# Two transformer blocks on one core: earlier first decays, later second head sums, and modulation products between the passes

## The diff under test

The change does three things in the first block. On ScalarE the decays of levels 0 and 1 stand at step 6, ahead of the rounding of chunks 4 and 5, and no longer at step 7 behind it. On TensorE the second head sum of each pair (steps 31 and 39) stands behind the third pass of its chunk, and no longer ahead of that pass. And in chunks 0 to 23 `mod_step` stands behind the high products or behind the token half, and no longer at the chunk's start, ahead of the step 2s of the mixers. The programs of VectorE, GpSimd and SyncE are unchanged.

```diff
@@ ScalarE, mixers(it, at)
-                if at == DIAG_AT + 1:
+                if at == DIAG_AT:
                     decay(it, 0)
                     decay(it, 1)
@@ TensorE, mixers(it, at)
-                if at in HEAD_SUM_AT:
+                if at in HEAD_SUM_AT[::2]:
                     head_sum(it, HEAD_SUM_AT.index(at))
@@ TensorE, the loop over units and chunks
             for it in range(UNITS):
                 for s in range(OUT1):
-                    mod_step(it, s)
                     mixers(it, 2 * s)
                     if s in (GV, RV):
                         token_half(it, s, 0)
+                        mod_step(it, s)
                     elif s in (GV + 1, RV + 1):
                         token_half(it, s - 1, 1)
+                        mod_step(it, s)
                     else:
                         high_products(it, s, when=(lambda k: h_ready.after(it, k + 1)) if s == 0 else None)
                         if it and s == 0:
                             y_summed(it - 1)
+                        mod_step(it, s)
                         mixers(it, 2 * s + 1)
                         low_products(it, s)
+                        if 2 * s + 1 in HEAD_SUM_AT:
+                            head_sum(it, HEAD_SUM_AT.index(2 * s + 1))
```

## The computation

```python
def hybrid_layer(x, c_act, positions, w_mod, b_mod, pre_gain, post_gain, w_in, ...):
    mod = c_act @ w_mod + b_mod
    shift, scale, gate = jnp.split(mod[:, None, :], 3, axis=-1)
    h = rms_norm(x, pre_gain) * (1.0 + scale) + shift
    proj = h @ w_in                      # 13 parts: attention, retention, gated linear attention, gates
    ...
    a_out = sliding_window_attention(aq, ak, av, sinks) * jax.nn.silu(ag)
    r = retention(rq, rk, rv)
    r_out = rms_norm(r) * jax.nn.silu(rg)             # root mean square by head
    log_a = jax.nn.log_sigmoid(ga @ gla_gate_w + gla_gate_b) / 16.0
    g = gated_linear_attention(gq, gk, gv, log_a)     # decay = exp(b_i - b_j), b = cumsum(log_a)
    g_out = rms_norm(g, gla_norm_gain) * jax.nn.silu(gg)
    y = jnp.concatenate([a_out, r_out, g_out], axis=-1) @ w_out
    return x + gate * rms_norm(y, post_gain)
```

## Where the time went without the edit

| what | before |
|---|---|
| median time | 4101.25 us (3 runs, 4098.95 to 4106.1) |
| profiled execution, its own time | 4100.48 us |
| span in the profile | 4098.7 us, mean granted clock 0.964 |
| TensorE (PE) busy | 3759.9 us, 92% |
| VectorE (DVE) busy | 2117.6 us, 52% |
| ScalarE (ACT) busy | 1749.9 us, 43% |
| GpSimd (POOL) busy | 1780.6 us, 43% |

### Profiler output for the unedited kernel

The page is one execution under the profiler, slowest core; times in us unless marked ns, Lnnn a source line. Parts: engine busy times, 40 slices in busy tenths (PEclk is TensorE's granted clock), DMA queues, the critical chain, the costliest instruction groups (busy, mean ns, idle before and its releaser), DMA issues.

```text
span 4098.7 us, 61807 instructions
## 1 busy us (share of the span) xinstructions
PE 3759.9 (92%) x22636; PEld 3031.2 (74%) x22636; DVE 2117.6 (52%) x3220; ACT 1749.9 (43%) x2935; POOL 1780.6 (43%) x1288
## 2 busy tenths in 40 slices
PE   4999999999996899887999999999899889999997
PEld 3767777777775777656888897887677668887886
DVE  5445545446444566657324655236667564336234
ACT  3355355354353444545224453235444453334233
POOL 1443444444432422324454785454322345445544
PEclk8999999999998899998999999999999999999998
DMA  6333433433422321112233453222221122323233
GB/s 246 127 119 124 147 113 128 135 123 125 140 103 88 111 74 52 55 49 83 92 97 94 140 166 103 94 96 77 85 80 52 57 72 92 93 92 98 92 93 102
DMA packets 127207, 421.28 MB, mean 103 GB/s; under 512 B 17408, under 2 KB 19088, under 8 KB 126352
## 3 DMA queue, kind: packets, MB, share of 16 engines
q1 hardware_dynamic: 120080, 407.45, 30.2%
q10 hardware_dynamic: 6912, 10.90, 0.8%
HBM read 397.32 MB, written 6.29 MB: 98 GB/s over the span
## 4 chain that ended last, share of the span: by engine, by line
PE 53%; DVE 8%; ACT 3%; issue 2%; POOL 1%; DMA 0%; SPq 0%; ACTq 0%; DVEq 0%; POOLq 0%
PE lin L2585 28%; PE lin L2594 14%; PE lin L2839 2%; DVE tmp L2225 2%; PE bankO L2710 2%; PE bankT L2652 2%; PE lin L2615 1%; DVE x L2258 1%; DVE y L2257 1%; ACT whi L1856 1%; PE bankT L2559 1%; DVE staged L2237 1%; PE scores L2685 1%; DVE h_lo L2248 1%; POOL wlo L1837 1%
## 5 line engine op out<-in xcount | busy, mean ns | idle before, releaser
L1837 POOL TENSOR_TENSOR wlo<-late_raw,whi 128x512 fp32r<-128x512 f32 x456 | 640.7, 1428 | 821.4 <-PE lin L2594 488.1
L1837 POOL TENSOR_TENSOR wlo<-wraw,whi 128x512 fp32r<-128x512 f32 x452 | 636.7, 1433 | 741.3 <-PE lin L2594 479.8
L2585 PE MATMUL lin<-h_hi,whi 128*128 128x512 f32 (+1 forms) x1856 | 693.4, 381 | 40.2 <-ACT y L2136 14.0
L2585 PE MATMUL lin<-h_lo,whi 128*128 128x512 f32 (+1 forms) x1856 | 680.8, 374 | 0.0
L505 POOL TENSOR_TENSOR wlo<-wraw,whi 128x512 fp32r<-128x512 f32 x260 | 361.4, 1411 | 455.2 <-PE lin L1156 294.9
L2585 PE MATMUL lin<-a_hi,whi 128*128 128x512 f32 (+1 forms) x1280 | 476.0, 379 | 18.0 <-ACT tmp L2145 13.8
L2585 PE MATMUL lin<-a_lo,whi 128*128 128x512 f32 (+1 forms) x1280 | 472.2, 376 | 0.0
L1856 ACT ACTIVATE whi<-late_raw 128x1024 fp32r<-128x1024 f32 x228 | 239.2, 1057 | 533.3 <-PE lin L2585 410.7
L1856 ACT ACTIVATE whi<-wraw 128x1024 fp32r<-128x1024 f32 x226 | 237.3, 1057 | 498.7 <-PE lin L2585 415.9
L2585 PEld LDWEIGHTS lin<-h_hi,whi 128*128 128x128 f32 x1856 | 356.8, 192 | 121.2 <-issue 22.2
L2594 PE MATMUL lin<-h_hi,wlo 128*128 128x512 f32 (+1 forms) x1856 | 430.6, 375 | 1.4 <-POOL wlo L1837 1.0
(11 more groups left out here) (363 smaller groups left out, 6617.1 us busy)
## 6 DMA issues: line engine op xcount, KB each, us to landing
wraw<-in_w SPq DMA_DIRECT2D x332, 512.0 KB, 3.5
late_raw<-in_w SPq DMA_DIRECT2D x212, 512.0 KB, 3.5
mod_ring<-in_w_ada SPq DMA_DIRECT2D x96, 512.0 KB, 4.6
mod_ring<-in_w_mod SPq DMA_DIRECT2D x32, 512.0 KB, 4.9
turn<-turn SPq DMA_DIRECT2D x144, 64.0 KB, 2.0
first_ring<-in_w_mod SPq DMA_DIRECT2D x16, 512.0 KB, 17.0
wraw<-in_dft_tokens SPq DMA_DIRECT2D x16, 512.0 KB, 3.5
late_raw<-in_dft_tokens SPq DMA_DIRECT2D x16, 512.0 KB, 3.5
```

Of the source, the lines that this page charges most:

```text
L1837: last = nc.gpsimd.tensor_tensor(wlo[:, s, half], raw_chunk[r][:, half], whi[:, s, half].bitcast(F32), ALU.subtract)
L2585: last = nc.tensor.matmul(bank[s][:, 0:p.w], whi[:, s, k * P:(k + 1) * P], h[:, k, 0:p.w], start=(k == 0 and h is parts[0]), stop=False)
```

## On the chip

The kernel now needs 0.51% more time.

Measured side by side, the changed kernel took 4121.22 us (median, 4120.33 to 4125.34) and the kernel before 4102.06 us (4098.95 to 4106.1): a ratio of 1.0051, with a 95% interval of 1.004 to 1.0063, so 19 us slower.

The account below looks back on a forecast made before the run. The prediction took TensorE, almost never idle, to bound the first block, so only its gaps and the clock after them counted: 4101 - 17 (head sums) + 30 (moved products) = 4114 us, decays giving nothing, range 4098 to 4129.

Parts of the forecast that it names:

- 30 us of cost: First block, moved modulation products: 7.4 us a unit lost at chunks 0, 5, 9, 13 and 17, 30 us over four units.
- 17 us of gain: First block, second head sums behind the third pass: about 1 and 3 us a unit saved, 17 us over four units.
- Second head sums: TensorE, first block: third pass fills the wait on the first logarithm; about 1 us (first pair), 3 us (second pair) saved.
- Early decays: ScalarE, chunks 2 to 4: log sums end some 3.5 us later, decays find no work; none of 11.0 us back.
- Chunk 0: Start of each unit: modulation products, formerly in the shadow of the late h_lo, are exposed; 1.1 us a unit lost.
- ScalarE's copies: Every fourth chunk the row copy waits, later copies come late: chunks 5, 9, 13, 17 lose 2.0, 1.1, 1.1, 2.1 us.
- The other side: ScalarE's lateness absorbed, decay gap closed: 17 + 11 + 7 us saved against 4 exposed, 4070 us; faster by over 0.2%: 0.12.

## Afterwards

### Why the forecast held, and which of its terms were off

**The main cause.** The kernel became slower, 4121.22 us against 4102.06 us, because the modulation products moved behind the high products or the token half while the instructions that take their results kept their place ahead of other work on ScalarE and VectorE. These engines run in program order: ScalarE's row copy waited 136.2 us in all (7.6 us before), VectorE's columns 105.0 us (14.7 us before), and what stood behind them came late. Moved alone, the products made the kernel 39.5 us slower (4143.41 against 4103.88 us). Put back, with the rest of the change kept, it took 4059.94 us. And with the products left in their new place but both takers put behind the other work of their chunk, it took 4078.4 us, 42.8 us less than the whole change. (These two were timed beside kernels before of 4103.88 and 4102.06 us, so the difference is good to some 2 us; the first block of the traces gives 42.2 us.) The last run is what shows the cause: most of the cost is not in where TensorE does these products, it is in who waits for them. Put back late, ScalarE's copies alone gave 33.2 us and VectorE's columns alone 14.5 us. Between the kernel with the products back (4059.94 us) and the one with the late takers, 18.5 us remain that the products' place costs by itself.

**Direction and size.** The forecast was 4114 us, 13 us slower, between 4098 and 4129; 19 us came. Its sum was 30 us of cost against 17 us of gain. The runs give 39.5 us of cost for the moved products and 22.2 us of gain for the other two parts beside them (4143.41 to 4121.22 us). Both terms were too small, and half of the error cancelled, so that the total came as near as it did is partly luck. The parts also hang together: with the products back the other two gained 44 us (4059.94 against 4103.88 us), with the products moved only about 22 us.

**Second head sums.** The forecast was 17 us saved, about 1 us in the first pair of a unit and 3 us in the second. Alone they saved 15.8 us (4088.13 us), 1.1 us in the first pair and 2.7 us in the second by the traces, and their wait fell from 19.7 to 2.8 us. The mechanism and the size held. What the third pass did not fill was the 0.7 us left ahead of the first pair's sum and, in both pairs, another 0.7 us ahead of the next modulation products, which wait for the second logarithm. In the whole change these products stand later, and the turn of the probabilities waits for the normalization instead, 0.6 us each time, where 0.7 and 1.2 us were forecast.

**Early decays.** The forecast said that the log sums would be held up behind VectorE's columns and that nothing of the 11.0 us would come back. The hold-up was there: the columns waited 6.01 us in one unit, the decays' first instruction 7.37 us, and a new wait of 5.2 us came ahead of chunk 4. But "nothing" was the step that failed. The first level's wait fell to 3.6 us, so the two waits together were 8.8 us, against 11.0 us before and 15.1 us with the products moved alone. And in chunks 2 to 5 TensorE was 5.0 us earlier over the four units with the decays moved and 5.4 us later with the products moved alone, so the early decays kept some 10 us even so. With the products back they gave 18.8 us in the first block, more than the 11.0 us of wait: the matmuls behind it ran faster too, 7.3 us less of TensorE's busy time.

**Chunk 0.** The forecast was 1.1 us a unit for products that had lain in the shadow of the late h_lo. With the products moved alone the first two chunks lost 7.9 us over four units, 2.0 a unit, and 8.4 us remained with both takers late. The mechanism held and the size was twice that. The products' 1.08 us account for half. The other half is clock, as far as unit 1 shows it (granted clock 0.62 over 6 us there, 1.00 before): without the products in front, the first high pass stood 2.47, 0.89 and 0.85 us for its h_lo, and from the sixth matmul on each took 0.63 us, where it took 0.40 to 0.50 us before.

**ScalarE's copies.** Forecast by unit were 2.0 us at chunk 5, 1.1 at 9, 1.1 at 13 and 2.1 at 17; in the traces the lag grew by 2.8 (chunks 6 to 8), 1.0, 1.3 and 3.8 us. The two short ones held, and the first was 0.8 us short. The most mis-sized one is chunk 17: its wait was 2.19 us as forecast, but the forecast left out the clock. The granted clock was 1.00 over the 4 us with the gap and 0.66 over the 5 us behind it, and the third pass took 3.43 us instead of 2.11 us. The forecast had counted such stretches for the gaps that go, 1.7 us each, and not for the gaps that come. The clock is one of two levels, 1.2 or 2.4 GHz, so 0.66 is a mix of both. The page "TensorE: Matmul & The Clock Gate" of the Trainium skill, section "What's actually happening", also has two levels, the lower one for an engine that was idle; the slow pass right behind the gap fits that, though the clock did not fall behind every such gap (below).

**The other side.** The strongest way to a faster kernel, 4070 us with the lateness absorbed, did not come. With both takers late, so that little of the lateness reached TensorE, the time was 4078.4 us.

### What to carry to other kernels

When an instruction moves later on the producing engine, look at every engine that takes its result and ask what stands behind that taking in its program; here 0.60 us of copy and 0.17 us of columns, each at the head of a chunk, cost over 40 us by what stood behind them. Move the takers with the producer, or leave the producer. And price a new gap on TensorE with the slow stretch behind it, as for a gap that is taken away; both are possible losses and not sure ones.

### What the runs showed of the hardware that was not expected

The length of a gap on TensorE did not decide whether the granted clock fell behind it. The gap of 2.19 us ahead of the values products of chunk 17 stood in all four units, behind a stretch in which TensorE was fully busy. In the whole change the clock over the next 5 us was 0.66 or 0.67 each time, and the third pass took 3.44, 3.43, 2.82 and 2.75 us. With VectorE's columns late the same gap stood in the same four places, and the third pass took 2.11 us in three of them and 2.66 us in one. Unit 1 of that kernel, and then two rows of the kernel before:

```profile
536.26 1.08 PE L1369 MATMUL bankE<-big,av 128*64 128x256 f32 x8 [2.19 <-ACT av L734]
537.27 2.11 PE L1156 MATMUL lin<-h_hi,wlo 128*128 128x512 f32 x8
```

```profile
510.95 1.10 PE L1324 MATMUL bankM<-fin,ones 128*128 128x512 f32 x2 [2.45 <-ACT fin L625]
...
511.00:516.00 5.00, 5.00 (x51) 3.33 (x51) 1.24 (x2) 4.27 (x6) 0.00 (x0) 1.00 0.01 3
```

There too, after the 2.45 us ahead of the second head sum at 511 us the clock was 1.00 over the following 5 us, while after the 2.46 us at 551 us it was 0.66. Of two gaps of one length, one cost 1.7 us more than the other. What decides it, these runs do not show. Such a gap has to be priced with its slow stretch as a possible loss, and part of a measured gain or loss of this kind, 4.8 us in chunks 17 and 18 between these two kernels, is where the clock happened to fall.

The decays' early place, with the products at the chunk's start, saved 18.8 us of the first block where 11.0 us of wait went. So some 8 us, 2 us a unit, hung on what came behind the wait; the granted clock of 0.72 over the 6 us there in unit 1 of the kernel before is 1.7 us of it.
